# The seams of two FFNs: the last two blocks of FF1 and the first two of FF2 taken tile by tile

## The diff under test

`ff_items` replaces the list of items. In FF1 the last two blocks, in FF2 the first two, are taken with the tile as the outer loop: both blocks for tile 0, then both for tile 1, and so on; the other blocks stay as they were. Behind each down-projection of those blocks `pump` puts one step of a norm, where it put three in FF1's last block and two in FF2's first ones. Ahead of each `gu`, a norm whose `stat` is out is taken on to its `rstd`. The derived constants 3 to 8 are computed one block earlier. The order in which the weights are loaded is the same.

```diff
--- before.py
+++ after.py
@@ -272,6 +272,14 @@
         o.put("ada", u, bank=bank)
         o.give_back("ada", u)
 
+def ff_items(which, ntt):
+
+
+    if which == 0:
+        end = [(b, t) for t in range(ntt) for b in (NBLK - 2, NBLK - 1)]
+        return [(b, t) for b in range(0, NBLK - 2) for t in range(ntt)] + end
+    return [(b, t) for t in range(ntt) for b in (0, 1)] + [(b, t) for b in range(2, NBLK) for t in range(ntt)]
+
 def ff_order(o, which, tiles, rings, side):
 
 
@@ -284,11 +292,11 @@
                 side.pop(0)
 
     ntt = len(tiles)
-    items = [(b, step) for b in range(NBLK) for step in range(ntt)]
+    items = ff_items(which, ntt)
     prev = None
     for cur in items + [None]:
         b, step = cur if cur else (NBLK, 0)
-        first, last = which == 0 and b == 0, b >= NBLK - 1
+        first, last = which == 0 and b == 0, b >= NBLK - 2
         while side and side[0][0] <= step and not last:
             pump(1)
         riders = []
@@ -296,6 +304,8 @@
             riders = [(12 + 3 * (b - 1) + step - 1, bb) for bb in range(2)]
 
         def gate_up(jj):
+            while side and o.kinds["stat"] > o.kinds["rstd"]:
+                pump(1)
             gu = ("gu", which, b, tiles[step], jj)
             if riders:
                 o.rider[gu] = ("adap",) + riders[jj]
@@ -323,7 +333,7 @@
                 o.put("dn", which, prev[0], tiles[prev[1]], m, bank=rings["DN"].next())
                 if which == 1 and prev[0] == NBLK - 1:
                     o.put("out", tiles[prev[1]], m)
-                pump(3 if last else 2)
+                pump(1 if last or b < 2 else 2)
         if cur and step == ntt - 1:
             o.give_back("ffg", which, b)
             o.give_back("ffu", which, b)
@@ -336,7 +346,7 @@
             o.give_back("ffd", which, prev[0])
             if which == 0 and prev[0] == 0:
                 o.put("mixconst")
-            if which == 0 and prev[0] == 9:
+            if which == 0 and prev[0] == 8:
                 for i in range(3, 9):
                     o.put("der", i)
         prev = cur
```

## What the kernel has to compute

```python
def rms_norm(x, g):
    xf = x.astype(jnp.float32)
    y = xf * lax.rsqrt(jnp.mean(xf * xf, axis=-1, keepdims=True) + EPS)
    return (y * g.astype(jnp.float32)).astype(x.dtype)

def modulate(h, shift, scale):
    return h * (1.0 + scale) + shift

def swiglu(h, w_gu, w_dn):
    a, u = jnp.split(h @ w_gu, 2, axis=-1)
    return (jax.nn.silu(a) * u) @ w_dn

def trunk_layer(x, mod, lp, k_ctx=None, v_ctx=None):
    sh1, sc1, g1, sh2, sc2, g2, sh3, sc3, g3 = mod
    h = modulate(rms_norm(x, lp['g_ff1']), sh1, sc1)
    x = x + 0.5 * g1 * swiglu(h, lp['w_ff1_in'], lp['w_ff1_out'])     # FF1

    h = modulate(rms_norm(x, lp['g_mix']), sh2, sc2)
    proj = h @ lp['w_in']                                            # p | q | k | v | gates
    ...
    merged = gates[:, :, 0] * a + gates[:, :, 1] * b                 # pooling and attention branches
    x = x + g2 * (merged @ lp['w_out'])

    h = modulate(rms_norm(x, lp['g_ff2']), sh3, sc3)
    x = x + 0.5 * g3 * swiglu(h, lp['w_ff2_in'], lp['w_ff2_out'])     # FF2
    return x, k, v
```

## Where the time went without the edit

| | |
|---|---|
| time, median of 3 runs | 1617.6 us (1617.32 to 1617.64) |
| the profiled execution | 1620.03 us, span 1618.5 us on its slowest core |
| spans of the 8 cores | 1613.5 to 1618.5 us, mean granted clock 0.967 to 0.974 |
| PE busy | 1479.9 us, 91% of the span |
| DVE, ACT, POOL busy | 942.3 (58%), 492.7 (30%), 181.7 us (11%) |
| chain that ended last | PE 82%; ACT, DMA, issue and DVE 4% each |

### Profiler output for the unedited kernel

The page is one execution under the profiler, slowest core; times in us unless marked ns, Lnnn a source line. Parts: engine busy times, 40 slices in busy tenths (PEclk is TensorE's granted clock), DMA queues, the critical chain, the costliest instruction groups (busy, mean ns, idle before and its releaser), DMA issues.

```text
span 1618.5 us, 25417 instructions; the slowest of 8 cores (1613.5 to 1618.5 us)
## 1 busy us (share of the span) xinstructions
PE 1479.9 (91%) x8548; PEld 696.4 (43%) x8548; DVE 942.3 (58%) x1660; ACT 492.7 (30%) x739; POOL 181.7 (11%) x253
## 2 busy tenths in 40 slices
PE   1679999999999995698889998999899999999998
PEld 1224554455554442243444444444344444444443
DVE  2256666566666664465546554455466666666666
ACT  1552111111111125755646775054521111111110
POOL 2141000000000012300001220121200000000000
PEclk9889999999999997799999999999999999999999
DMA  9943333443333132456225555464322222122105
GB/s 169 241 91 57 66 66 57 69 71 66 66 66 57 36 92 104 91 130 147 48 60 141 128 141 163 78 157 78 53 40 40 39 40 40 35 34 37 26 1 208
DMA packets 35787, 134.69 MB, mean 83 GB/s; under 512 B 5072, under 2 KB 5200, under 8 KB 33616
## 3 DMA queue, kind: packets, MB, share of 16 engines
q0 software_dynamic: 22560, 79.88, 29.1%
q1 hardware_dynamic: 13104, 53.18, 9.9%
HBM read 191.95 MB, written 20.97 MB: 132 GB/s over the span
## 4 chain that ended last, share of the span: by engine, by line
PE 82%; ACT 4%; DMA 4%; issue 4%; DVE 4%; POOL 1%; DVEq 0%; ACTq 0%; POOLq 0%; SPq 0%
PE ps L852 49%; PE ps L912 19%; PE ps L1101 3%; DMA arena<-wts 3%; PE ps L1090 3%; PE ps L944 2%; PE ps L889 2%; PE ps L1059 1%; ACT arena L1145 1%; PE ps L1036 1%; DMA arena<-xin 1%; DVE arena L1326 1%; DVE arena L1263 1%; POOL arena L1559 1%; ACT arena L1173 0%
## 5 line engine op out<-in xcount | busy, mean ns | idle before, releaser
L852 PE MATMUL ps<-arena 128*128 128x512 bf16 (+1 forms) x4096 | 925.0, 374 | 20.7 <-DMA arena<-wts 6.1
L852 PEld LDWEIGHTS ps<-arena 128*128 128x128 bf16 x4096 | 397.4, 99 | 461.8 <-issue 52.9
L1326 DVE SCALAR_TENSOR_TENSOR arena<-ps,arena 128x512 f32<-128x512 f32 (+1 forms) x792 | 515.8, 713 | 7.2 <-PE ps L912 6.7
L912 PE MATMUL ps<-arena 128*128 128x512 bf16 (+1 forms) x1584 | 364.0, 370 | 29.6 <-DVE arena L1326 17.2
L1156 ACT ACTIVATE arena<-ps 128x512 f32<-128x512 f32 (+1 forms) x198 | 113.4, 573 | 810.6 <-PE ps L852 810.5
L1318 DVE TENSOR_TENSOR arena<-arena,ps 128x512 bf16<-128x512 f32 (+1 forms) x198 | 130.3, 658 | 371.6 <-PE ps L852 345.2
L912 PEld LDWEIGHTS ps<-arena 128*128 128x128 bf16 x1584 | 153.3, 98 | 206.5 <-issue 57.6
L1544 POOL DMA_DIRECT2D arena<-wts x150 | 80.2, 537 | 1117.3 <-PE ps L852 572.2
L1145 ACT ACTIVATE arena<-arena 128x512 bf16<-128x512 f32 (+1 forms) x108 | 80.3, 776 | 43.3 <-DVE arena L1263 23.0
L1263 DVE TENSOR_TENSOR arena<-arena 128x512 f32<-128x512 f32 (+1 forms) x92 | 60.9, 683 | 53.0 <-ACT arena L1136 37.1
L1221 ACT ACTIVATE arena<-ps 128x1024 bf16<-128x1024 f32 (+2 forms) x96 | 76.5, 830 | 15.6 <-PE ps L1036 15.4
(11 more groups left out here) (94 smaller groups left out, 692.1 us busy)
## 6 DMA issues: line engine op xcount, KB each, us to landing
arena<-wts POOLq DMA_DIRECT2D x150, 512.0 KB, 6.5
arena<-xin SPq DMA_DIRECT2D x8, 1024.0 KB, 14.0
xspill<-arena SPq DMA_DIRECT2D x4, 2048.0 KB, 6.5
arena<-xspill SPq DMA_DIRECT2D x4, 2048.0 KB, 14.3
yoT<-arena SPq DMA_DIRECT2D x32, 256.0 KB, 2.2
arena<-ebias SPq DMA_DIRECT2D x12, 640.0 KB, 6.2
arena<-ebias SPq DMA_DIRECT2D x8, 768.0 KB, 4.5
nkT<-arena SPq DMA_DIRECT2D x8, 256.0 KB, 5.0
```

What stands on the lines that cost most here:

```text
L852: mm = e.matmul(bank_ap(b)[:, 0:n], lhsT=w[:, kc, cs], rhs=xnview(kc, t), start=kc == 0, stop=kc == 7)
L912: mm = e.matmul(bank_ap(bk)[:, 0:n], lhsT=w[:, jj, m * 128:(m + 1) * 128], rhs=HB[:, HB_TURN[which, b, t] % 2, jj, 0:n], start=jj == 0, st ...
L1326: e.scalar_tensor_tensor(out=xview(m, t), in0=bank_ap(BANK["dn", which, b, t, m])[:, 0:n], scalar=DER[:, 6 * which + 2, m, cond:cond + 1], ...
```

## Timing with the edit

The kernel now needs 1.3% less time.

The changed kernel took 1596.21 us (median of 4 runs, 1595.88 to 1597.11), a ratio of 0.9866 to the kernel before, 95% interval [0.9852, 0.988]: 21.4 us faster.

The account below looks back on a forecast made before the run. TensorE was taken to bound the kernel except at the seams between stages. Gains of 16 (norms 0 and 1), 5 (norms 2 and 3), 1 (norm 4) and 3 (FF2) sum to 25 us, so 1593 us, range 1581 to 1605.

Parts of the forecast that it names:

- the waits on which it was built: FF1's last block: TensorE's down-projections and statistics wait behind VectorE's accumulations, 12.0 and 8.9 us, the longest 3.8 and 4.2.
- Norms 0 and 1 give back 16 us: End of FF1: with two blocks' work per norm, norms 0 and 1 nearly hide; some 16 of 20.7 us lost come back.
- Norms 2 to 4 give back 6 us (5 and 1): Norms 2 and 3 at the half-size tile give back some 5 of 11.8 us; norm 4 with the query projection, 1 of 17.
- FF2 gives back 3 us: FF2's start: 15.1 us of work take 20.00; the thinner norm gives back some 3 of the 4.9 us.
- Nothing is added: Weight loading: same weights loaded, six of eight slots merely held longer, key weights land during the query projection; nothing added on the path.
- The fear that the weights of the projections, freed later, would land late: Key, pooling and value weights land late behind spills; with norms 3 and 4 pushed into projections, 1622 us; slower had chance 0.04.

## Looking back

### Why the prediction was right, and where its sizes were off

The forecast was 1593 us, 25 us faster; measured were 1596.2 and 21.4. Where most of it would come from was right. One term of the change was left out of the sum, one was too high, and one came without its reason.

**The main cause.** In FF1's last block of the kernel before, each tile's norm for the mixer ran beside one item of matmuls (one block's work on one tile), 10.4 us. Its scale and modulate steps go back and forth between VectorE and ScalarE through two buffers, and VectorE, in order, does them between the accumulations that free the down-projection's PSUM banks. ScalarE, in order too, does the modulates ahead of the SiLU that the next down-projection needs. Kernel before, core 5, norm 0 (L1318 is the product of gate and up, L1156 SiLU):

```profile
608.19 1.40 DVE L1263 TENSOR_TENSOR arena<-arena 128x512 f32<-128x512 f32 x2 [0.46 <-ACT arena L1145]
...
609.51 1.41 DVE L1326 SCALAR_TENSOR_TENSOR arena<-ps,arena 128x512 f32<-128x512 f32 x2
...
610.40 1.25 PE L912 MATMUL ps<-arena 128*128 128x512 bf16 x4 [2.45 <-DVE arena L1326]
...
611.30 0.81 ACT L1145 ACTIVATE arena<-arena 128x512 bf16<-128x512 f32 x1 [0.80 <-POOL arena L1559]
612.13 1.28 ACT L1156 ACT_TABLE_LOAD   x1
613.43 0.60 ACT L1156 ACTIVATE arena<-ps 128x512 f32<-128x512 f32 x1
...
614.20 0.69 DVE L1318 TENSOR_TENSOR arena<-arena,ps 128x512 bf16<-128x512 f32 x1 [3.28 <-ACT arena L1156]
614.80 2.72 DVE L1326 SCALAR_TENSOR_TENSOR arena<-ps,arena 128x512 f32<-128x512 f32 x4
615.80 3.57 PE L889 MATMUL ps<-arena 128*128 128x512 bf16 x8 [4.15 <-DVE arena L1326]
```

A down-projection waits 2.45 us for accumulations that stand behind scales. Then norm 1's statistics wait 4.15 us, and there VectorE itself stood idle for 3.28: SiLU came behind the last modulate and a table load. The forecast had the first of these; the second, in the longest of the waits on which it was built, it put down to VectorE's queue alone.

So TensorE waited, and its granted clock read 0.87 and 0.68 in two stretches. With scale and modulate cut from 512 columns to 16, the old kernel took 26.2 us less of its 206.4 from the last ride-along matmul (the modulation's small matmuls, which end with FF1's block 8) to the first value projection. The change hides a good part of the same chain by two means together: each norm gets two blocks' items, 20.7 us of matmuls, and its steps lie one instead of three behind each down-projection. That stretch went to 188.1 us. With the thinning but the old order it was 200.6 us, with the new order but the old density 195.5 (both with all the rest of the change): neither does it alone. Thinned without room, the norms move into the projections (the statistics of queries and keys waited 14.3 us for ScalarE); given room but still dense, they hold up the down-projections (17.5 us).

**Norms 0 and 1 give back 16 us: right kind, somewhat less.** This is where the forecast put most of the gain, by hiding each under two blocks' matmuls. From the last ride-along matmul to the statistics of norm 2 took 124.3 us before and 101.3 after. Those statistics now come earlier in the program: of FF1's matmuls 13.8 us are left behind them, where 5.2 were (16 matmuls of 512 columns take 3.45 us), so 8.6 of the 23.0 are only moved. The gain is 14.4 us. Without the rule on rstd, judged below, the same stretch took 99.0 us, a gain of 16.7: what is missing here is the rule's.

**Norms 2 to 4 give back 6 us (5 and 1): too high.** These are the norm that ends beside the 256-token tile and those that meet the first projections. The same sum for the rest up to the first value projection: 82.6 us before, 86.7 after, and 8.6 moved in, so 4.5 us (the parts are medians of their own and add up to 18.9, the whole to 18.3). Some 24 us are still lost in this part. By the order of the program norm 2 ends and norm 3 starts beside the 256-token tile, whose items hold half the work, and norm 4 shares ScalarE with the norms of queries and keys, for whose squares TensorE waits 9.6 us. How the 24 us divide was not tested.

**The rule on rstd was priced at nothing: this is the step that failed.** The change takes a norm whose statistics are out on to its rstd (Ln and Exp) ahead of each gate and up, and the forecast's sum has no term for it. It costs about 3.5 us: without it the changed kernel took 1595.5 us, with it 1599.0 on the same chip. That is about the whole gap of 3.2 us between forecast and result, and 2.4 of it lie between the statistics of norms 0 and 2. The rule puts Ln and Exp, with a table load ahead of them and one behind, in front of the SiLU that the next down-projections wait for: that SiLU starts 4.3 us after its matmuls begin, and 2.0 without the rule. Each load takes 1.28 us. The rule adds none (13 ahead of Ln and 10 ahead of SiLU either way); it only places them worse.

**FF2 gives back 3 us: right in size, not in reason.** It fell from 474.1 to 471.3 us. The forecast put this down to the thinner norm, one step instead of two behind each down-projection; but with the old density and the new order FF2 took 471.8 us, and with the old order and the thinner norm 471.1. So either seems enough at FF2's start. A second trace of the changed kernel has 472.1, so differences under 1 us are not to be read here, and why either is enough stays open.

**Nothing is added: right.** The fear that the weights of the projections, freed later, would land late did not come true: no wait on a weight load stands among TensorE's waits at the seam, though the DMA share there rose to 0.98 and 0.99 in two slices of 10 us, and the mixer behind it takes 424.1 us where it took 423.6.

The Trainium skill, page "ScalarE: Activation LUTs", section "What ACT_TABLE_LOAD costs", gives about 1283 ns for a table load, and the 1.28 us of these traces agree. It adds a drain of about 1380 ns to each switch; here the measurement decides, and none shows: a load that began at 590.65 us was followed by its function at 591.95, and the next load began at 593.37, when the Exp before it, begun at 592.73, had taken its 0.63 us. The same page of the Trainium skill, section "Table sets: the hidden batching unit", says that Ln and Exp share a set and that a kernel should batch by set. The trace agrees with the first, as no load stands between Ln and Exp; and the rule's 3.5 us at the same number of loads are a case for looking at where a switch falls on the path as well as at how many there are.

### What to carry to other kernels

When a chain of small steps on in-order engines runs beside matmuls, ask two things apart: how much matmul work there is for one chain (here 10.4 us against 20.7), and how densely its steps stand among those that TensorE waits for. Mending only one left most of the wait or turned it into another one here; a tile-by-tile order over two blocks, for the price of holding both blocks' weights, gives the room that thinning needs. And price every line of a change that moves a step in a queue, by what stands behind the step on that engine.

### What was not expected of the hardware

Cutting scale and modulate from 512 columns to 16 took much from VectorE (776 to 173 ns) and GpSimd (1267 to 221 ns) but only half from ScalarE (808 to 394 ns). The groups of modulate and scale in the kernel before, core 5, 592:657:

```profile
L1145 ACT ACTIVATE arena<-arena 128x512 bf16<-128x512 f32 x24 | 18.5, 808 | 9.5 <-POOL arena L1559 5.0 <-DVE arena L1263 4.6
L1263 DVE TENSOR_TENSOR arena<-arena 128x512 f32<-128x512 f32 x18 | 13.7, 776 | 6.5 <-ACT arena L1136 3.7 <-ACT arena L1145 2.7
L1559 POOL TENSOR_TENSOR arena<-arena 128x512 f32<-128x512 f32 x6 | 7.6, 1267 | 47.0 <-ACT arena L1145 47.0
```

The same, cut to 16 columns, core 0, 592:640:

```profile
L1146 ACT ACTIVATE arena<-arena 128x16 bf16<-128x16 f32 x24 | 8.6, 394 | 3.6 <-DVE arena L1264 2.2 <-POOL arena L1560 1.2
L1264 DVE TENSOR_TENSOR arena<-arena 128x16 f32<-128x16 f32 x18 | 2.9, 173 | 6.0 <-ACT arena L1136 3.9 <-ACT arena L1146 1.4
L1560 POOL TENSOR_TENSOR arena<-arena 128x16 f32<-128x16 f32 x6 | 1.3, 221 | 35.1 <-ACT arena L1146 35.1
```

An ACTIVATE with scale and bias both read from memory still takes 0.39 us at 16 columns. From the two widths, an estimate: (808 - 394) / 496 = 0.83 ns for a column and some 380 ns that no narrower tile takes away. By this estimate, cutting a tile into more, narrower steps would lengthen ScalarE's share of such a chain.
